# Decoder layer: large transfers begun by ScalarE's queue, the last inverse in other buffers, letter orders written anew

### What is the reference?

```python
def reference(x, norm_w, w_in, ...):
    h = rms_norm(x, norm_w[l, 0])
    proj = h @ w_in[l]                       # one projection for three mixers
    (dn_qkv, dn_z, dn_b, dn_a, cf_u, n_q, n_kc, n_vc, n_ks, n_vs, n_kw, n_vw, n_gate) = split_cols(proj, IN_SPLITS)
    o_dn = gated_deltanet(dn_qkv, dn_z, dn_b, dn_a, ...)
    o_cf = conformer_conv(cf_u, ...)
    o_nsa = nsa_mixer(n_q, n_kc, n_vc, n_ks, n_vs, n_kw, n_vw, n_gate, ...)
    mix = jnp.concatenate([o_dn, o_cf, o_nsa], axis=-1) @ w_out[l]
    x = x + rms_norm(mix, norm_w[l, 1])
    h = rms_norm(x, norm_w[l, 2])
    f = (jax.nn.silu(h @ ffn_w_gate[l]) * (h @ ffn_w_up[l])) @ ffn_w_down[l]
    return x + rms_norm(f, norm_w[l, 3])

# in gated_deltanet, for each head and chunk of 64 tokens:
    qkv_c = silu(causal_depthwise_conv(qkv, conv_w)); q = l2norm(q); k = l2norm(k)
    kk = einsum("bhnid,bhnjd->bhnij", k, k)
    a_mat = where(strict, kk * beta[..., :, None] * decay, 0.0) + eye(c)
    u = triangular_solve(a_mat, v * beta[..., None], ...)
    w = triangular_solve(a_mat, k * (beta * exp(gam))[..., None], ...)
```

### Which lines change?

ScalarE's instruction stream, not SyncE's, now begins the weight loads from the fifth tile on (`L`), the stores of queries (`Q`) and of plain rows (`P`), the last three of the six stores of long convolutions (`W`) and the loads for the mixers (`M`), each behind the same wait as before. SyncE keeps the small ones: decay rows, early rows, keys, stores, inverses, and the first three stores of long convolutions. The last group's `D` and `X` move from `late` to `early_d` and `by_token`; the second and third groups take their `D` from, and the third its `X` in, the conformer's buffer `cf_buf` and the slots of `early_bc`. The waits for `T_VC` go, waits for the conformer's store, for all stores of `early_bc` and for earlier groups come. All letter orders are new, those of the mixers too, and three waits of TensorE are added.

```diff
 IN_SYNC_ORDER = (
-    "RRRVRRRVRRRPRSEEEVKKKTKTERKTEKERTVGEPRKTEKTEKTKTEGEGGRRVKTPERKTEGKTGKTEGERKTVKETMMMQMMQPTRRTGGGPRQPPMRCCRPPPPMPGG")
+    "VSEEEVVKKCCKTKTEKTKEETKTGKETKEETKTEKTKEETKGETKTGGKEETKETTTGGGGGGGG")
 IN_GPSIMD_ORDER = (
-    "RRRRRRRRRRGEEEWWWERWEEWWEWREWEWEWEGRWRREWEWGEEWWRGEWRRRRRRR")
+    "RRRRGRREEWWEWRRRRRREWEWEWREWEWEWERWREEWWEWGERWEWEWGRRGRRRRRR")
 IN_SCALAR_ORDER = (
-    "RRRRVNNRRNNSRRRRRRRRVRNNRNNRRRRRRRRRVRRNNSNNRREEERRRRREVREEVRERRRRREERGERRRRERVVRRRRREGREREERRVNNRERRRRRCCRVGRRNCRRRRRCC"
-    "RRRRRRRRG")
+    "LRRLRRLRSVRRNNNNSRRRLRRLRRLEREVRENNNNRRRRLRLRRLRRVRNPRNNNLRCCRCRCCRRLRRLVRWVREREREPRLRERERERRERRLRLNEEVQGVRNEWRQRRPELRER"
+    "ERRGRRRLRPLVVRNMMMRRWLQRRMPMRRRPLMRPGLRRLRRPRRPRRPRPRPMG")
...
 SYNC_ORDER = (
-    "FFFNAAVEFVVFIIFAVVVFFVANNFFAFAIFFAFAFAAFIAAOOAAAAEOOOOO")
+    "FFFNAAVEVIIFFAVFFAFNNVVAFFAFFIVVFAAAAFFIAAAFAAAOOEOOOOO")
...
@@ -376,8 +346,8 @@
             def inverses():
                 for g in range(NT // DN_GROUP):
                     yield
-                    if g == NT // DN_GROUP - 1:
-                        sp.wait_ge(summed, nth(row_of[T_VC], 1) + 1)
+                    if g == 1:
+                        sp.wait_ge(cf_sent, 32)
                     early.load_blocks(sp, g)
...
+            def raws():
+                for r in range(4, NR):
+                    yield
+                    act.wait_ge(lo_done, r - RAW + 1)
+                    act.dma_start(w_raw[:, r % RAW, :], prm["w_in"][ROWS[r][0]]).then_inc(raw_in[r % RAW], 16)
...
+            def values():
+                for tile in conv_long[3:]:
+                    yield
+                    act.wait_ge(silu_done, 1 + convolved.index(tile))
+                    act.dma_start(dkv[:, :, tile - T_DK, :], work[:, :].rearrange("p (t c) -> p t c", c=P)).then_inc(conv_sent, 16)
...
+            weave({"R": takes(), "V": silus(), "N": roots(), "S": decays(), "C": conformed(), "E": exponentials(), "G": turns(),
+                   "L": raws(), "Q": queries(), "P": plain_rows(), "W": values(), "M": for_mixer()}, IN_SCALAR_ORDER)
...
-        self.D, self.X = ([part[0:self.count, 0:n * n].rearrange("p (i c) -> p i c", c=n)] * self.last
-                          + [self.late[0:self.count, at].rearrange("p (i c) -> p i c", c=n)]
-                          for part, at in ((d, LATE_D), (by_token, LATE_X)))
+        self.D, self.X = ([part[0:self.count, 0:n * n].rearrange("p (i c) -> p i c", c=n) for part in parts] for parts in (
+            (d, cf_buf, slots[:, n * n:], d), (by_token, by_token, slots, by_token)))
...
     def clear(self, pool, g):
         me, n = self.cleared, DN_BLOCK
-        if 0 < g < self.last:
-            self.is_sent(pool, g - 1)
+        if g == 1:
+            self.is_sent(pool, 0)
+        elif g == 2:
+            self.all_stored(pool)
+        elif g == 3:
+            self.is_sent(pool, 1)
```

More of the change, by code:

```diff
@@ L104 @@
 IN_TENSOR_ORDER = (
-    "RRRRRRRRRRNNSNNRRRRRRRRRRRRRRRRRRRRRRRRRNNRNNRRRRRRRRRRRRRRRRRRRRRRRRRRRRSRNNSRNNRRRRRRRRRRRRRERERRRERRERRRRRRRRRRRRRRRR"
-    "RRERRRERRRERRERRRRRRRRRRRRRRRRRRRRRRRERRRRRERRRERERRRRRRRRRRRRRRRRRRRRERRRERRNENCRRRERRRRRRRRRRRRRNCRRRRRRRRRRRRRRRRRRRR"
+    "SRRRRRRRRRRRRNNSNNRRRRSRRRRRRRRRRRRRRRRRRRRRRNNRNNRRRRRRRRRRRRRRRRRRRRRRRRRRRRNNRNNRRCRRRCRRRRRRRRRERRRRERRRERRERRRRRRER"
+    "RRERRRERRRRRRRERRRERRERRRRRRRRRNERRRRRERRERNRRRRERRRRRRERRERRRRRRRRRRRRRRRRRRRRRRRRNRRRRRRRRRRRRRRRRRRRRRRRRRRRRRRRRRRRR"
@@ L107 @@
     "RRRRRRRR")
 IN_SYNC_ORDER = (
-    "RRRVRRRVRRRPRSEEEVKKKTKTERKTEKERTVGEPRKTEKTEKTKTEGEGGRRVKTPERKTEGKTGKTEGERKTVKETMMMQMMQPTRRTGGGPRQPPMRCCRPPPPMPGG")
+    "VSEEEVVKKCCKTKTEKTKEETKTGKETKEETKTEKTKEETKGETKTGGKEETKETTTGGGGGGGG")
 IN_GPSIMD_ORDER = (
-    "RRRRRRRRRRGEEEWWWRERWEEWWEWREWEWEWEGRWRREWEWGEEWWRGEWRRRRRRR")
+    "RRRRGRREEWWEWRRRRRREWEWEWREWEWEWERWREEWWEWGERWEWEWGRRGRRRRRR")
 IN_SCALAR_ORDER = (
-    "RRRRVNNRRNNSRRRRRRRRVRNNRNNRRRRRRRRRVRRNNSNNRREEERRRRREVREEVRERRRRREERGERRRRERVVRRRRREGREREERRVNNRERRRRRCCRVGRRNCRRRRRCC"
@@ L114 @@
-    "RRRRRRRRG")
+    "LRRLRRLRSVRRNNNNSRRRLRRLRRLEREVRENNNNRRRRLRLRRLRRVRNPRNNNLRCCRCRCCRRLRRLVRWVREREREPRLRERERERRERRLRLNEEVQGVRNEWRQRRPELRER"
+    "ERRGRRRLRPLVVRNMMMRRWLQRRMPMRRRPLMRPGLRRLRRPRRPRRPRPRPMG")
 IN_VECTOR_ORDER = (
-    "VVVVSNSVVCVCVCCCCCCCNCCVCVCVCVCCCSCSNEVEVEVVVEGGGGGGEGGGEGGGEGGEGGVVVVVGGGGGGGGEGGGGEGGGGEEVGVGVGVGEGGEGGNGNGEGCGEGVGGGN"
-    "CGGGGGGGGGGGGGGGG")
+    "VVSVVSSNSVCVCVCVCCCCCCNCCCVCVCVCVCCCNCCVVEVVEVEEEEGGGEGGGEGGEGGGVGVGEGVGVGENVENEGGGGGEGGEGGGEGGGGGGVVVVVGGGGGGNGGGGGGGGG"
@@ L119 @@
+    "GGGGGGGGGGGGGGGGG")
 TENSOR_ORDER = (
[L120 to L123, removed]
+    "FVFVFVFFKAFVFAFAFKAFACKACFACVFVACAFNANCNFNANCNFNANCNAFNANFNNCNFNNACVFVAFNCNANNCNANNCNANNCNANNANCNNANCNNCNANCNANNANCNNANC"
@@ L124 @@
+    "NVFNCNNANCNNANANCAFCVFFCFANCNANNCNANNANCNNCNANNANCNNANCNNCNANNCNANNANANNCNANNCNFNNCNFNNCNANNCNNANNCNNANNCNNCNNCNNANNNNAC"
+    "NFNCNANFNNCAFNCNANCNFNCNANNANCNNACFFAFNANCNNANCNNANCNNCNANNCNANNCNANNCNANCNCNNCNANNANCNCNANNCNCNNNNENCNNNCNCNNCNNNCNNNNN"
+    "NENNNNNNNNNNNNNNNNNNNNNNNNNNNNNNNNNNNNNNNNNNONOOOOOO")
 SYNC_ORDER = (
-    "FFFNAAVEFVVFIIFAVVVFFVANNFFAFAIFFAFAFAAFIAAOOAAAAEOOOOO")
+    "FFFNAAVEVIIFFAVFFAFNNVVAFFAFFIVVFAAAAFFIAAAFAAAOOEOOOOO")
 GPSIMD_ORDER = (
-    "KCNNCCNCCNCCCCCCCCCFCFNCOCCCNCCNCCCCCCCCCECECEEOOOOOOOO")
+    "KCNNCCNCCNCCCCCCCCCCCCCCNCCCFCNCFCNCOCCCCECECEEOOOOOOOO")
@@ L128 @@
 SCALAR_ORDER = (
-    "AKAKAAAAANNNANANANNNNNAAANNNNANNNAANNNANAANNNNAANANNNNNANNAANNFNNNANFANANNNNNNONNANANANNNNANANANNNANNAANNNNAANANNNANNANA"
-    "NNANAANNNNAANNNNNNENENNNNNENONNNENNONNNNOONOOOO")
+    "AKAAAKAAANNANNANANNNNNAANANNNANANNANANNAANNNANANAANANNANNAANNNANNAANANNNNNANNANNANNNNNANFANNANNNNNFANANNAANANOANNNNNANAA"
+    "NNNANNANENENNNNNENNNENNNNNNNNONNNNNONNNNOONOOOO")
 VECTOR_ORDER = (
-    "KVKVKFKFVVFVFFFKKAKVKVKFFFFKVFVKFCAFCVFCNNCNNAFNCCNFNCANFNCNFCFFNACNCFNFCNCNFNCNANCNFCNCNNNCANCFNCNNNACNFCNCFNCNNCANFFCN"
@@ L133 @@
-    "CFNFCNFFFNNAFNCFFFCCCNCANCNNCNNCNCNCNCANCNNCANCNCNCNCNCNACNCNNCNCNANCNCNCNNCNACNCNCNCNCCCNCNCCECNENECNCCCNCNCCENNEENN")
+    "KFKFKFKFVFVVKKFKAKFKFFVKFCKACFCFCVFVNNANNCFNCFNCNFAFNCFNNCFVVNCFNCANCNCNCNACNCNNCNCNANCNFCVNCNNNCAFCFFCVFCNCNACNCNCNCNCA"
+    "NCNNCANCFNCFNCNCCCCCANCFNFNNCNNCFNFCNACNFFFCNCNNACFFNFFCNCNCNCANCNCNCNNCCNCCANNCNCNCCECNNNECENCCCNCNCCENNENENNNNNNNNN")
 def weave(streams, order):
@@ L208, in project_in @@
         own_work = sc.sb("own_work", [P, 2, OWN])
-        cf_gate, cf_val = sc.sb("cf_gate", [P, 2, HIST + OWN]), sc.sb("cf_val", [P, 2, HIST + OWN])
+        cf_buf = sc.sb("cf_buf", [P, 2 * 2 * (HIST + OWN)])
+        cf_gate, cf_val = (cf_buf[:, n * 2 * (HIST + OWN):][:, 0:2 * (HIST + OWN)].rearrange("p (c t) -> p c t", c=2) for n in range(2))
         cf_conv = sc.sb("cf_conv", [P, 2, OWN])
@@ L249, in project_in @@
         conv_long, conv_own = [t for t in longs if t >= T_DQ], [t for t in shorts if t >= T_DQ]
-        early.takes(sc, by_token, row_sb, sm_banks)
+        early.takes(sc, by_token, cf_buf, row_sb, sm_banks)
         beta, gam, nsa_gate = gates[:, :, 0:6], gates[:, :, 6:12], gates[:, :, 12:30]
@@ L306, in load_x @@
                 sp.dma_start(xt[:, t % XT, :], x[t * P:(t + 1) * P, :]).then_inc(x_in[t % XT], 16)
-            def stored(tile):
-                f = longs.index(tile)
-                sp.wait_ge(row_sent[f % 2], 16 * len([t for t in longs[f % 2:f + 1:2] if t in KEYS_VALUES]))
             def raw(r):
@@ L315, in raw, with key_rows @@
                 sp.dma_start(w_raw[:, r % RAW, :], prm["w_in"][ROWS[r][0]]).then_inc(raw_in[r % RAW], 16)
-            def raws():
-                for r in range(4, NR):
+            def key_rows():
+                for tile in conv_long[0:3]:
                     yield
[L320 to L328, removed]
-                    sp.dma_start(dkv[:, :, tile - T_DK, :], work[:, :].rearrange("p (t c) -> p t c", c=P)).then_inc(conv_sent, 16)
[L331 to L349, removed]
+                    sp.wait_ge(n_normed, NORMED.index(tile) + 1)
+                    sp.dma_start(dkv[:, :, tile - T_DK, :], work[:, :].rearrange("p (t c) -> p t c", c=P)).then_inc(conv_sent, 16)
             def decay_rows():
@@ L390, in conformed @@
                     sp.dma_start(mixed[:, c, :], cf_sq[:, c, :]).then_inc(cf_sent, 16)
[L392 to L414, removed]
             load_x(0)
@@ L437, in _ @@
             first.constants(sp)
-            weave({"R": raws(), "V": convolved_rows(), "Q": queries(), "P": plain_rows(), "S": decay_rows(), "E": early_rows(), "K": early_keys(),
-                   "T": early_stores(), "G": inverses(), "C": conformed(), "M": for_mixer()}, IN_SYNC_ORDER)
+            weave({"V": key_rows(), "S": decay_rows(), "E": early_rows(), "K": early_keys(), "T": early_stores(), "G": inverses(),
+                   "C": conformed()}, IN_SYNC_ORDER)
             sp.wait_ge(cf_sent, 32)
@@ L482, in clears @@
                         pool.wait_ge(rows_copy, 2)
-                    if g == NT // DN_GROUP - 1:
```

(88 more changed lines are left out.)

### Where does the old version spend its time?

The page is one execution under the profiler, slowest core; times in us unless marked ns, Lnnn a source line. Parts: engine busy times, 40 slices in busy tenths (PEclk is TensorE's granted clock), DMA queues, the critical chain, the costliest instruction groups (busy, mean ns, idle before and its releaser), DMA issues. The chain is left out here.

```text
span 1006.1 us, 16685 instructions; the slowest of 8 cores (982.4 to 1006.1 us)
## 1 busy us (share of the span) xinstructions
PE 861.9 (86%) x6762; PEld 725.4 (72%) x6762; DVE 527.8 (52%) x1057; ACT 396.9 (39%) x617; POOL 274.2 (27%) x192
## 2 busy tenths in 40 slices
PE   3799999978795846883699999999999499999996
PEld 2577778767584635782677778876788389999995
DVE  4654497552859148595447555444451463334432
ACT  6462753524042113521135444444444453333332
POOL 4212202244270232222003001120025132444431
PEclk9999999999797869895789999999999779999999
DMA  7322113465644628978534211400003594444511
GB/s 258 100 84 73 63 42 105 128 152 118 157 100 128 138 53 156 268 201 196 121 102 100 61 41 33 145 18 10 2 9 105 146 323 162 183 182 182 186 61 42
DMA packets 91116, 119.13 MB, mean 118 GB/s; under 512 B 44448, under 2 KB 72736, under 8 KB 87328
## 3 DMA queue, kind: packets, MB, share of 16 engines
q1 hardware_dynamic: 91040, 118.06, 41.4%
HBM read 97.89 MB, written 20.15 MB: 117 GB/s over the span
## 5 line engine op out<-in xcount | busy, mean ns | idle before, releaser
L73 PE MATMUL proj_acc<-layer_h_new,proj_w_hi 128*128 128x512 f32 (+2 forms) x296 | 110.3, 372 | 14.3 <-ACT proj_own L523 8.2
L2535 POOL TENSOR_TENSOR out_w_lo<-out_w_raw,out_w_hi 128x1024 fp32r<-128x1024 f32 x22 | 73.4, 3339 | 131.1 <-ACT out_w_hi L2594 131.1
L74 PE MATMUL proj_acc<-layer_h_new,proj_w_hi 128*128 128x512 f32 (+2 forms) x296 | 107.1, 362 | 0.0
L75 PE MATMUL proj_acc<-layer_h_new,proj_w_lo 128*128 128x512 f32 (+2 forms) x296 | 106.7, 361 | 0.0
L73 PE MATMUL out_bank<-out_h_hi,out_gu_hi 128*128 128x256 f32 x352 | 101.2, 288 | 2.9 <-DVE out_h_lo L2670 2.9
L74 PE MATMUL out_bank<-out_h_lo,out_gu_hi 128*128 128x256 f32 x352 | 101.1, 287 | 0.0
L75 PE MATMUL out_bank<-out_h_hi,out_gu_lo 128*128 128x256 f32 x352 | 101.1, 287 | 0.0
L460 POOL TENSOR_TENSOR proj_w_lo<-proj_w_raw,proj_w_hi 128x1024 fp32r<-128x1024 f32 x25 | 61.7, 2470 | 139.0 <-ACT proj_w_hi L501 138.9
L73 PE MATMUL proj_acc<-layer_h_old,proj_w_hi 128*128 128x512 f32 x160 | 68.0, 425 | 14.9 <-POOL proj_w_lo L460 14.9
L73 PEld LDWEIGHTS proj_acc<-layer_h_new,proj_w_hi 128*128 128x128 f32 x296 | 58.5, 198 | 24.2 <-issue 9.7
L73 PEld LDWEIGHTS out_bank<-out_h_hi,out_gu_hi 128*128 128x128 f32 x352 | 69.3, 197 | 4.1 <-DVE out_h_lo L2670 3.3
(11 more groups left out here) (364 smaller groups left out, 1998.9 us busy)
## 6 DMA issues: line engine op xcount, KB each, us to landing
out_gu_raw<-in_w_gate_up SPq DMA_DIRECT2D x22, 1024.0 KB, 6.6
proj_w_raw<-in_w_in SPq DMA_DIRECT2D x26, 512.0 KB, 4.8
out_w_raw<-in_w_down SPq DMA_DIRECT2D x22, 512.0 KB, 3.5
turn_xt<-in_x SPq DMA_DIRECT2D x16, 512.0 KB, 4.9
dkv<-proj_work SPq DMA_DIRECT2D x6, 1024.0 KB, 7.0
proj_early_bc<-rows SPq DMA_DIRECT2D x32, 192.0 KB, 7.0
layer_late<-dkv SPq DMA_DIRECT2D x16, 384.0 KB, 4.8
proj<-proj_row SPq DMA_DIRECT2D x4, 1024.0 KB, 4.6
```

Source lines behind the costliest of these rows:

```text
L73: pe.matmul(out, w_hi, a_hi, start=start, stop=False)
L74: pe.matmul(out, w_hi, a_lo, start=False, stop=False)
L75: return pe.matmul(out, w_lo, a_hi, start=False, stop=stop)
L2535: eng.tensor_tensor(w_lo[:, j % WIDE, :], w_raw[:, j % WIDE, :], w_hi[:, j % WIDE, :].bitcast(F32), ALU.subtract).then_inc(w_lo_d, 1)
```

### How fast was the old version?

| | us |
|---|---|
| time before, median of 2 | 1003.19 (998.32 to 1008.07) |
| profiled execution, its own time | 1007.88 |
| its span, slowest core (core 2) | 1006.1 |
| other cores, shortest and longest span | 982.4 and 1005.6 |
| busy in the span: TensorE / VectorE / ScalarE / GpSimd | 861.9 / 527.8 / 396.9 / 274.2 |
| mean granted TensorE clock | 0.926 |

### What was expected?

The prediction took TensorE, busy 86% of the span, to bound the kernel. Its terms, 15 + 7 + 3 + 4 - 3 = 26 us, gave 977 us, 8 times in 10 between 950 and 1004 us.

### What happened to the run time?

Slower: a run takes 1.4% more time than it did.

| | before | changed |
|---|---|---|
| median of all runs, us | 999.17 (10 runs) | 1017.99 (11 runs) |
| ratio of the undisturbed runs | 1 | 1.0141, 95% interval 1.0088 to 1.0194 |
| profiled execution, its own time, us | 1007.88 | 1015.27 |
| its span, slowest core (core 2 in both), us | 1006.1 | 1013.5 |

The kernel became slower by about 1.4%, some 14 us, where 977 us had been forecast. In some executions the cores of one die run at a lower clock and take longer; the ratio leaves these out, the medians of all runs do not.

What follows compares the result with a forecast made beforehand.

Steps and rivals of the forecast that it cites:

- The change lets the last inverse begin before the projection's end: Projection: the last inverse can begin before its end, so VectorE fills its own idle time; no separate size given.
- The two long queue waits: SyncE's queue: 61.8 us at weight loads and 42.6 us at convolution stores, taken out of the small transfers' way.
- Half of the weight and key waits go: Projection: half of TensorE's waits for weight tiles' low parts (21.1 us) and keys (8.5 us) go, about 15 us.
- A third of the waits for VectorE's masked products go: Projection: a third of TensorE's 22.0 us of waits for VectorE's masked products, between substitution steps, goes, 7 us.
- About 3 us of clock are won back: Between 200 and 500 us: about 3 us won back through TensorE's clock, 0.66 in the longest gap's stretch.
- The mixers start 4 us faster: Start of the mixers: inverse-block loads come further forward in the queue, for perhaps 4 of 13.4 us.
- ScalarE's issues and blocking waits cost 3 us: ScalarE, which empties the banks: about 40 issues of some 0.4 us and blocking waits cost about 3 us.
- The rival that I named: A quarter of over 100 us of queue waits reaches TensorE through ScalarE: about 1029 us; slower by over 2%, 0.09.
- The sum: Whole kernel: 15 + 7 + 3 + 4 - 3 = 26 us won, so about 977 us.

### Why was the prediction wrong?

**The cause of the measured outcome.** The projection's end is set by the last of the four inverses, and the change made that inverse start late. Its blocks could have been loaded at about 378 us, but in SyncE's fixed order their load stands behind both stores of the third inverse. The first of these waits for VectorE until 409 us; the second waits until 423 us for ScalarE, which is held by the large transfers that it now has to begin and by their waits; and the load itself then took 12.6 us to issue, where it had taken 2.2 us in a lull of the DMA engines. VectorE stood still for 31.3 us, the last inverse ran from 440 to 463 us, and TensorE, with its last projection matmul done at 444 us, waited 22.1 us for the stage to close, against 3.8 us before. With this one load moved ahead of the two stores, and all else as changed but one wait of VectorE that this needs, that wait was 4.4 to 5.3 us and the ratio to the kernel before 0.999 (0.9941 to 1.0039) instead of 1.0141 (1.0088 to 1.0194).

**The change lets the last inverse begin before the projection's end, so that VectorE can fill its idle time.** This step failed. Its memory was indeed free, but freedom of memory is not a place in the queue. The new SyncE letters end in three stores and eight letters of the inverses, and inside that stream a group's load always follows the stores of the group before. I had read the waits that were removed and not those that the stream still had. With the last group back in its old memory and with its old waits, the close still cost 21.2 us in the mean of the cores, as with the new one (21.5 us).

**The two long queue waits leave the way of the small transfers.** Half right. The wait of 61.8 us at weight loads left SyncE's queue. The 42.6 us at convolution stores stood at the three stores of normed keys, which the change leaves on SyncE; they grew to 98.9 us. TensorE no longer waits for keys all the same.

**Half of the weight and key waits go, about 15 us.** The direction was right, and the size was not far off: on the slowest core these two waits fell from 29.6 to 9.4 us, by 20.2, and the 8.2 us for a bank vanished as well.

**A third of the waits for VectorE's masked products go, 7 us.** Wrong in sign. They rose from 22.0 us in 4 waits to 36.6 us in 11. VectorE in turn waited 42.3 us for GpSimd's weighted decays, 11.3 us before; a further 5.8 us came on for the sums of squares. All waits of TensorE in the projection proper so went from 62.6 (22.0 + 21.1 + 8.5 + 8.2 + 2.8) to 54.6 us (36.6 + 9.4 + 6.9 + 1.7), a gain of 8, not of 22. In the mean of the eight cores the last matmul of the projection ended 8.8 us sooner, at 437.5 instead of 446.4 us. Why the decays came later was not tried.

**About 3 us of clock are won back.** This may have come, but its worth was not separated: from 90 to 435 us the granted clock was 0.93 in the mean of the eight cores, and 0.91 before. At the close it fell further, on the slowest core to 0.57 from 450 to 475 us, and 0.64 before.

**The mixers start 4 us faster.** This did not come. The wait of 13.4 us for inverse blocks is gone, but 7.2 us for keys and values and 6.5 us for VectorE's copies stand there now. On the slowest core it is 331.7 us (466.5 to 798.2) from TensorE's first matmul of the mixers to SyncE's first load for the feed-forward layer, and 331.4 before.

**ScalarE's issues and blocking waits cost 3 us.** There were 62 issues instead of 40, for 35 us of ScalarE's queue on the slowest core. The rival that I named, waits that block ScalarE and reach TensorE through full banks, is not what happened: no wait for a full bank shows among TensorE's. What ScalarE's blocked stream did was hold the third inverse's turn for some 11 us. That alone was not the limit either: with the turn ahead of a part of these transfers, and the load 5.5 us sooner behind the third inverse, the load took 17.8 instead of 12.6 us to issue and the wait at the close stayed at 21.2 us in the mean of the cores. With 2 MB of the mixers' loads also taken out of its way, the load took 8.2 to 11.5 us and the wait fell to 16.1 us. So large transfers begun on ScalarE do slow SyncE's small ones. That it happens by competing for the DMA engines fits their shares, given further down, and was not tested by itself.

**The sum.** In the profiled executions, in the mean of the eight cores, the projection gained 8.8 us and the close lost 17.4 us (21.48 - 4.04), so that the mixers began 8.6 us later (459.0 instead of 450.4 us). The timed loss is about 14 us. A part of the difference lies in the profile of the kernel before, which took 1007.88 us where the median is 999.17: its feed-forward layer, which the change leaves alone, took 218.0 us in the mean of the cores, from TensorE's last matmul of the mixers on, and 215.8 in the changed kernel's profile. The rest stays open.

The kernel with the one load moved forward is not measurably faster than the kernel before. In its profile TensorE ends the projection 7.8 us sooner (438.5 us) and begins the mixers 7.3 us sooner (443.1 us) than in the profile of the kernel before. A gain of 7.3 us is 0.7%, and the interval of 0.9941 to 1.0039 ends at 0.6%. So the timed runs do not bear out the whole of it, and how much of the projection's gain is real stays open.

### What carries over to other kernels?

When a change takes a buffer wait away, follow the load that it frees through the queue that issues it: a load that stands in order behind a store of a result is as late as that result, whatever memory it writes. Look for the engine that ends a stage last, and put the loads that it needs as far forward as their data allow. And a second issuing queue frees the order of the issues, not the DMA engines: a small load that the path waits for should not be issued into a stretch where the other queue has its largest transfers.

### What did the runs show of the hardware?

Four loads of 96 KB each, in runs of 32 floats (128 bytes), took very different times to issue. The table gives the range over the eight cores, and what share of the 16 engines' time the two queues took during the issue:

| | to issue, us | ScalarE's queue | SyncE's queue |
|---|---|---|---|
| kernel before, one queue | 2.2 to 3.8 | none | 35 to 65% |
| changed, load ahead of the third inverse's stores | 4.7 to 7.9 | 40 to 51% | 33 to 52% |
| changed, third inverse turned sooner, 2 MB of the mixers' loads later | 8.2 to 11.5 | 62 to 70% | 26 to 43% |
| changed | 11.9 to 13.5 | 74 to 79% | 21 to 34% |
| changed, third inverse turned sooner | 17.8 to 22.0 | 75 to 88% | 16 to 19% |

From row to row the share of ScalarE's queue and the time to issue rise together. The third and the last row differ by the 2 MB alone; the others differ in more. The kernel before differs from the changed one in two things: its load had no second queue beside it, and it fell into a lull. On the slowest core the stretch of its issue, and then that of the changed kernel's (columns as above, the DMA share last but one):

```profile
418.00:421.00 3.00, 0.76 (x3) 0.76 (x4) 2.39 (x2) 2.92 (x5) 2.19 (x1) 0.72 0.59 143
```

```profile
423.00:436.00 13.00, 13.00 (x74) 11.74 (x72) 0.00 (x0) 3.69 (x6) 3.40 (x2) 0.85 1.00 277
```

So how much of the step from 2.2 to 12.6 us is the second queue, and how much only that the engines were full, was not separated. Over the whole stretch from 400 to 445 us the engines were nearly full in either kernel (0.96 before, 0.86 changed). The queues' shares in the changed kernel in that stretch (packets, MB, share of the 16 engines; q10 is ScalarE's, q1 SyncE's):

```profile
q10 hardware_dynamic: 5014, 9.92, 75.1%
q1 hardware_dynamic: 3344, 1.18, 10.9%
```

SyncE's queue moved 3344 packets, of 353 bytes in the mean, in a tenth of the engines' time, while ScalarE's took three quarters with packets of 1,978 bytes. The Trainium skill, in "DMA: Bandwidth & Descriptors", section "Issuing engines are not separate DMA queues", says that DMAs of scalar, sync and gpsimd run on the same 16 engines and interleave, and that issuing from several engines only saves the sequencer's time. These runs agree that the two queues share the engines: the small load sped up from 18.7 to 11.5 us on core 4 when a part of the other queue's transfers was moved away.
